# First two wide projection blocks in alternate quarters, key and value tiles turned on the way through memory, no barrier between the two stages

### Which function is being tuned?

```python
h = _rmsnorm(x, norm_w)
q_a, k_a, v_a, z_a, q_i, k_i, w_i, qkv_b, z_b, a_b, b_b = _split_proj(h @ w_in)
o_a = _dsa_attention(q_a, q_i, w_i * IDX_SCALE, k_all, v_all, ki_all, P)   # index scores, top-k, softmax
o_a = o_a * jax.nn.silu(z_a)
conv_out = jax.nn.silu(_causal_conv(qkv_b, conv_state, conv_w))
q_b, k_b, v_b = jnp.split(conv_out, ...)                                   # q and k are l2-normed
g = -jnp.exp(a_log) * jax.nn.softplus(a_b + dt_bias); beta = jax.nn.sigmoid(b_b)
o_b, s_new = _gated_delta(q_b, k_b, v_b, g, beta, delta_state, CHUNK)
#   per chunk: m = I + strict(kb k^T * decay); sol = m^-1 [v*beta, kb*exp(gc)]; then a scan over chunks
o_b = _rmsnorm(o_b, gnorm_w) * jax.nn.silu(z_b)
y = x + jnp.concatenate([o_a, o_b], axis=-1) @ w_out
```

### Which lines change?

- The quarters of blocks 0 and 1 run in the order 0a 1a 0b 1b 0c 0d 1c 1d. Seven quarters are split while x arrives, where it was four.
- VectorE adds all 16 squares into one total, and TensorE multiplies that by ones once.
- The first three late narrow blocks are computed between the last eight wide blocks, into one bank.
- Each convolved key and value block, and the two blocks of attention values, are turned in squares of 32 by VectorE and stored to memory so that they lie with tokens first; the heads load them so and TensorE doesn't turn them. GpSimd also writes the inverse's diagonal blocks turned, and they are stored and loaded a second time.
- The two stages are in one program block for each engine; semaphores take the place of the barrier. The schedule of the heads is placed anew.

The diff, cut, and without its changes of indentation:

```diff
+FIRST_PIECES = [(0, 0), (1, 0), (0, 1), (1, 1), (0, 2), (0, 3), (1, 2), (1, 3)]
     for j in range(H):
+        order += [early[j]] if j in early else []
         order += [("conv", H + j, C_B + (2 * H + j) * P)]
-        FIRST_CHUNKS = (0, 1, 6, 10)
+        FIRST_CHUNKS = (0, 1, 6, 8, 10, 12, 14)
...
-                def sum_squares(pair):
-                    pe.wait_ge(paired, pair + 1)
+            def sum_squares():
+                pe.wait_ge(added, KT - 1)
                     for g, (a, b) in enumerate(GROUPS):
-                        last = pe.matmul(rel_bank[g][:, 0:b - a], ones, square_pairs[pair % 2][:, a:b], start=pair == 0, stop=pair == KT // 2 - 1)
+                    pe.matmul(bank[sum_banks[g]][:, 0:b - a], ones, square_total[:, a:b], start=True, stop=True).then_inc(summed, 1)
...
+            def add_squares(k):
+                dve.wait_ge(squared, k + 1)
+                if k > 1:
+                    dve.wait_ge(added, k - 1)
+                V.tensor_tensor(square_total, x[0] if k == 1 else square_total, x[k % XS], ALU.add).then_inc(added, 1)
...
+                if kind == "late":
+                    pe.wait_ge(sums_out, 1)
+                    out = bank[LATE_BANKS[BLOCKS[s][1]]][:, BLOCKS[s][1] * OWN:(BLOCKS[s][1] + 1) * OWN]
...
-                pe.wait_ge(narrow_out, len(NARROW))
-                pe.wait_ge(sums_out, 1)
-                for n in range(EARLY_LATE):
-                    for c in range(NCH):
-                        late_chunk(pe, n, c, bank[LATE_BANKS[n]][:, 0:OWN], own, late_raw, late_loaded, late_steps_done)
...
+            def store_natural(act, n, of, tail, stored):
+                for b in range(P // BLOCK):
+                    rows = slice(b * BLOCK, (b + 1) * BLOCK)
+                    to = scratch["natural"][n, 0:NT, :, rows].rearrange("n (b t) f -> t (n b) f", t=BLOCK)
+                    act.dma_start(to, of[rows, 0:SEQ].rearrange("t (b f) -> t b f", f=BLOCK)).then_inc(stored, 16)
+                    act.dma_start(scratch["natural"][n, NT, 0:DEC_T, rows], tail[(b + 1) * BLOCK - DEC_T:(b + 1) * BLOCK, 0:BLOCK]).then_inc(stored, 16)
...
                 def wide_conv(j):
...
                     convolve(ybuf[:, :], cbuf, H + j, CONV_OUT, convolved)
+                if j:
+                    dve.wait_ge(nat_stored, 16 * NAT_STORES * j)
+                V.transpose(ynat[:, 0:SEQ], ybuf[:, 0:SEQ])
+                V.transpose(ynat[:, SEQ:], ybuf[:, CONV_OUT - BLOCK:]).then_inc(y_turned, 1)
...
 # heads, GpSimd and SyncE
+                    pool.tensor_copy(block_a[:, :, :], block_t[:, :, :].rearrange("p r c -> p c r")).then_inc(inverted.sem, 1)
+                    sp.dma_start(scratch["block_u"].rearrange("t b r c -> (t b) r c"), block_a[:, :, :]).then_inc(inverse_out.sem, 16)
+                    for b in range(DIAGS):
+                        sp.dma_start(U16[rows, :, rows], scratch["block_u"][0:NT, b, :, :].rearrange("t r c -> r t c")).then_inc(t16_loaded.sem, 16)
 # heads, TensorE
-                    of = [keys(h, n, t) for t in range(2 * i, min(2 * i + 2, TILES)) for n in range(2)]
-                    for k, tile in enumerate(of):
-                        last = pe.transpose(quad(turn_bank("N_turn", h, i))[:, k, :], tile, ident)
+                    for k in range(OWN_TILES):
+                        last = pe.transpose(quad(turn_bank("N_turn", h, i))[:, k, :], queries(h, k), ident)
-                            last = pe.transpose(quad(turn_bank("V_turn", h, n))[:, i, :], vT[:, kv, t * P:(t + 1) * P], ident)
-                        last = pe.transpose(quad(f_banks(h, "first")[g % 2])[:, t - lo, :], T16[:, t, :], ident)
```

More of the change, by code:

```diff
@@ L39 @@
 CONV = 4
+BLOCK = 32
+NAT_STORES = 2 * P // BLOCK
 C_Q, C_K, C_V, C_Z = 0, 1024, 1280, 1536
@@ L233, in project_window @@
         dve_step, masks_ready, convolved, oconvolved, silued = map(sem, ["dve_step", "masks_ready", "convolved", "oconvolved", "silued"])
-        FIRST_CHUNKS = (0, 1, 6, 10)
-        pieces = []
-        for s, (kind, j, _) in enumerate(BLOCKS):
+        FIRST_CHUNKS = (0, 1, 6, 8, 10, 12, 14)
+        pieces = [("wide", *piece) for piece in FIRST_PIECES]
+        for s, (kind, j, _) in list(enumerate(BLOCKS))[2:]:
             pieces += [("wide", s, c) for c in range(NCH)] if s in WIDE else [("narrow", s, 0)]
@@ L270, in steps_when_used @@
         def steps_when_used(m):
-            w, c = divmod(m, NCH)
+            w, c = chunk_of(m)
+            if w < 2:
+                return sum(3 if c == NCH - 1 else 1 for _, c in FIRST_PIECES[:m + 1])
             return 6 * w + (c + 1 if c < NCH - 1 else 6)
@@ L280, in stored_number @@
             return narrow_of(s) - 8
[L282 to L323, removed]
-                    for c in range(NCH):
[L325 to L342, removed]
-                    else:
[L344 to L383, removed]
-                for m in range(NCH, NCH * len(WIDE)):
-                    if m == NCH * max(w for w, s in enumerate(WIDE) if s <= pieces[GATES_LOAD - 4][1]):
-                        pool.wait_ge(masks_ready, 2)
-                        pool.memset(abT[:, TOK:], 0.0).then_inc(gates_cleared, 1)
-                    low_part(m)
-            @block.scalar
-            def _(act):
-                def high_part(m):
-                    s, c = WIDE[m // NCH], m % NCH
-                    n = s * NCH + c
-                    act.wait_ge(raw_loaded[slot(n)], 16 * (n // RAW + 1))
-                    if m >= 2:
-                        act.wait_ge(wide_steps, steps_when_used(m - 2))
-                    nc.scalar.activation(wH[m % 2][:, :, :], raw[slot(n)][:, :, :], ACT.Copy).then_inc(high_ready, 1)
-                def wide_store(s):
-                    kind, j, _ = BLOCKS[s]
-                    w = wide_of(s)
-                    act.wait_ge(evacuated, 3 * (w + 1))
-                    act.dma_start(scratch["wide"][w, :, 0:TOK], flat).then_inc(wide_stored, 16)
-                    to = io["idx_T"] if kind == "keys" else io["kv_T"][j]
-                    act.dma_start(to, flat[0:ID if kind == "keys" else P, OWN_FROM:TOK]).then_inc(extra_stored, 16)
-                def last_three(n, of, prompt_end):
-                    ends = of[:, prompt_end - HIST:prompt_end - HIST + 2 * DEC_T].rearrange("p (e t) -> p e t", e=2)[:, :, 0:HIST]
-                    nc.scalar.activation(own_tails[:, n, :, :], ends, ACT.Copy)
-                def wide_finish(s):
-                    w = wide_of(s)
-                    act.wait_ge(convolved, w - FIRST_CONV + 1)
-                    nc.scalar.activation(ybuf[:, :], ybuf[:, :], ACT.Silu).then_inc(silued, 1)
@@ new lines, in project_gpsimd, with low_part @@
+        def project_gpsimd(pool):
+            def low_part(m):
+                w, c = chunk_of(m)
+                pool.wait_ge(high_ready, m + 1)
+                pool.tensor_tensor(wL[m % 2][:, :, :], raw[slot(chunk_number(WIDE[w], c))][:, :, :], wH[m % 2][:, :, :].bitcast(F32), ALU.subtract).then_inc(low_ready, 1)
+            for k in range(KT):
+                if k == 0:
+                    low_part(0)
+                pool.wait_ge(window_low, k + 1)
+                pool.tensor_tensor(own[:, k, :], hH[:, k, TOK - OWNX:].bitcast(F32), hL[:, k, TOK - OWNX:].bitcast(F32), ALU.add).then_inc(own_whole, 1)
+                if k and k in FIRST_CHUNKS:
+                    low_part(FIRST_CHUNKS.index(k))
+            for m in range(len(FIRST_CHUNKS), NCH * len(WIDE)):
+                if m == NCH * max(w for w, s in enumerate(WIDE) if s <= pieces[GATES_LOAD - 4][1]):
+                    pool.wait_ge(masks_ready, 2)
+                    pool.memset(abT[:, TOK:], 0.0).then_inc(gates_cleared, 1)
+                low_part(m)
+            pool.wait_ge(wide_steps, 6 * len(WIDE))
+            for place in (*R["natk"], R["natv"]):
+                pool.memset(place[:, NT, :], 0.0).then_inc(nat_cleared, 1)
@@ new lines, in narrow_finish, with relu @@
+            def narrow_finish(s):
+                j, n = BLOCKS[s][1], stored_number(s)
+                act.wait_ge(oconvolved, j + 1)
+                nc.scalar.activation(oy[n % 2][:, :], oy[n % 2][:, :], ACT.Silu).then_inc(silued, 1)
+                count[0] += 1
+                act.wait_ge(silued, count[0])
+                act.dma_start(scratch["own"][j, :, :], oy[n % 2][:, :]).then_inc(own_stored[n % 2], 16)
+            def relu(u):
+                kind, hd, half = units[u]
+                act.wait_ge(rel_done, u + 1)
+                if u >= 2:
+                    act.wait_ge(acc_done, u - 1)
+                rows, width = (P, 512) if kind == "prompt" else (DEC_T, LS)
+                nc.scalar.activation(relued[u % 2][0:rows, 0:width], rel_bank[u % 3][0:rows, 0:width], ACT.Relu).then_inc(relu_done, 1)
@@ new lines, in project_scalar @@
+            square(KT - 1)
+            for i, (kind, s, c) in enumerate(pieces):
+                before = pieces[i - 1] if i else None
+                if i == len(FIRST_CHUNKS) - 1:
```

(149 more changed lines are left out.)

1004 lines of the change are left out of this document (502 added, 502 removed).

### What did one profiled run look like?

One profiled execution on the slowest core, in us unless ns is written; L12 is line 12 of the kernel. 1 busy time (PEld: TensorE's weight loads), 2 busy tenths in 40 slices (PEclk: granted clock), 3 DMA queues, 4 the chain that ended last, 5 costly groups with the idle time before them and its releaser, 6 DMA issues. The chain is left out here.

```text
span 1126.0 us, 18862 instructions; the slowest of 8 cores (1103.8 to 1126.0 us)
## 1 busy us (share of the span) xinstructions
PE 1036.9 (92%) x7503; PEld 969.4 (86%) x7503; DVE 534.8 (47%) x988; ACT 311.8 (28%) x770; POOL 306.8 (27%) x445
## 2 busy tenths in 40 slices
PE   4987999999999999999999679899999997898996
PEld 4787767899999999999999568799898896688896
DVE  4740044325888888433443204335545555753323
ACT  5710133211111111112211025425425336331102
POOL 3510011121111221222222022661554554540001
PEclk9999999999999999999999869899999998999999
DMA  7538601423344444322123756554344412137831
GB/s 215 183 105 197 167 29 31 97 61 97 97 104 106 108 104 101 83 78 71 67 70 98 173 139 165 167 172 123 107 101 132 127 50 63 32 88 228 246 130 42
DMA packets 80316, 128.20 MB, mean 114 GB/s; under 512 B 28236, under 2 KB 34900, under 8 KB 80100
## 3 DMA queue, kind: packets, MB, share of 16 engines
q1 hardware_dynamic: 63444, 93.54, 30.4%
q10 hardware_dynamic: 16784, 33.46, 10.6%
HBM read 111.30 MB, written 15.66 MB: 113 GB/s over the span
## 5 line engine op out<-in xcount | busy, mean ns | idle before, releaser
L548 PE MATMUL big<-hH,wL 128*128 128x344 f32 (+1 forms) x960 | 312.3, 325 | 3.8 <-POOL wL L376 3.8
L550 PE MATMUL big<-hH,wH 128*128 128x344 f32 (+1 forms) x960 | 309.4, 322 | 0.0
L549 PE MATMUL big<-hL,wH 128*128 128x344 f32 (+1 forms) x960 | 308.4, 321 | 0.0
L548 PEld LDWEIGHTS big<-hH,wL 128*128 128x128 f32 x960 | 181.4, 189 | 8.7 <-POOL wL L376 4.9
L549 PEld LDWEIGHTS big<-hL,wH 128*128 128x128 f32 x960 | 181.5, 189 | 0.1
L550 PEld LDWEIGHTS big<-hH,wH 128*128 128x128 f32 x960 | 181.4, 189 | 0.0
L376 POOL TENSOR_TENSOR wL<-late_raw,wH 128x512 fp32r<-128x512 f32 x56 | 75.5, 1349 | 319.2 <-ACT wH L400 319.2
L913 PE MATMUL big<-own,late_raw 128*128 128x144 f32 x768 | 116.3, 300 | 24.6 <-DMA late_raw<-in_w_in 22.8
L913 PEld LDWEIGHTS big<-own,late_raw 128*128 128x128 f32 x768 | 105.6, 201 | 30.4 <-DMA late_raw<-in_w_in 24.3
L687 DVE TENSOR_TENSOR region<-big,inv_rms 128x344 f32<-128x344 f32 (+1 forms) x47 | 24.0, 518 | 178.5 <-PE big L550 164.4
L1401 ACT ACTIVATE window<-big 128x512 f32<-128x512 f32 (+3 forms) x125 | 59.7, 485 | 170.8 <-PE big L1634 46.9
(11 more groups left out here) (280 smaller groups left out, 1712.4 us busy)
## 6 DMA issues: line engine op xcount, KB each, us to landing
late_raw<-in_w_in SPq DMA_DIRECT2D x114, 256.0 KB, 4.7
late_raw<-in_w_in ACTq DMA_DIRECT2D x81, 256.0 KB, 3.4
region<-in_w_in SPq DMA_DIRECT2D x49, 256.0 KB, 4.6
window<-in_w_out SPq DMA_DIRECT2D x18, 512.0 KB, 8.0
wide_scratch<-region ACTq DMA_DIRECT2D x16, 521.5 KB, 5.7
region<-in_x_T SPq DMA_DIRECT2D x16, 520.0 KB, 5.3
window<-wide_scratch SPq DMA_DIRECT2D x10, 521.5 KB, 4.5
region<-in_w_out SPq DMA_DIRECT2D x10, 512.0 KB, 8.1
```

Of the source, the lines that this page charges most:

```text
L548: pe.matmul(o, wL[m % 2][:, k, :], hH[:, kk, a:b], start=first, stop=False)
L549: pe.matmul(o, wH[m % 2][:, k, :], hL[:, kk, a:b], start=False, stop=False)
L550: last = pe.matmul(o, wH[m % 2][:, k, :], hH[:, kk, a:b], start=False, stop=end)
```

### How long did it take before?

| | |
|---|---|
| median of 3 runs | 1122.05 us |
| profiled execution | 1127.82 us, span of its slowest core 1126.0 us |
| spans of all cores | 1103.8 to 1126.0 us |
| TensorE busy | 1036.9 us (92%) |
| VectorE, ScalarE, GpSimd busy | 534.8, 311.8, 306.8 us |
| DMA | 128.20 MB, 80316 packets, 28236 of them under 512 B |
| TensorE busy in 0 to 20, 20 to 40, 40 to 60, 60 to 80 us | 6.24, 17.95, 19.13, 17.86 us |
| TensorE busy in 620 to 640, 640 to 660 us | 14.38, 10.93 us; granted clock 0.94, 0.64 |
| TensorE busy, 700 to 800, 800 to 900, 900 to 1000 us | 92.23, 97.25, 86.72 us |

### Faster or slower?

Run time went up by 1.3%.

The changed kernel takes 1136.66 us (median of 20 runs), the kernel before 1124.16 us in as many runs beside it. The ratio is 1.0134, 95% interval 1.011 to 1.0157: slower by 1.3%, about 15 us, where 1061 us had been forecast. The profiled execution of the changed kernel took 1135.49 us, its slowest core (0) 1133.3 us.

What follows compares the result with a forecast made beforehand. The prediction took TensorE to set the order in all three places: 1122 - 15 (start) - 25 (meeting) - 22 (heads) = 1060 us. It forecast 1061 us, between 1038 and 1092 us.

Steps and rivals of the forecast that it cites:

- the stores: Stores of turned blocks: 18 times 4,096 pieces of 128 bytes, eight more ScalarE issues for each; nothing taken off.
- The rival: Small pieces choke DMA queues; 16 conv blocks wait some 5 us each (80 us); near 1140 us; slower had 0.07.
- The longer chain of the inverse: In the heads, twice as many small transfers from the inverse to its first use; nothing taken off.
- The start: Up to the first narrow block: 13 us less of ones matmuls, short waits for x filled; 15 us less.
- The meeting: Three narrow blocks behind the last wide one, 630 to 670 us, placed between wide blocks: 25 us less.
- The transposes: In the heads, about 226 TensorE transposes go, 37 us of busy time; counted as 22 us less.

### Why was the prediction wrong?

**The main cause: the stores were priced in the DMA engines, and cost on ScalarE's sequencer.** The prediction listed the pieces of 128 bytes and the eight issues for each block, and took off nothing for them, since TensorE hardly waited on ScalarE before and the DMA engines were at 0.2 to 0.46. Both readings were true of the kernel before and said nothing of this load. ScalarE also splits the weights in a high and a low part for TensorE. While it issues nine DMAs in 6.6 us, the split of the next weights stands behind them. TensorE's waits for the split grew from 0.3 to 16.5 us, and one of 14.9 us came up behind the last wide block, where an issue took up to 3.8 us. With two large stores in place of the eight the kernel took 0.988 of the kernel before (0.9783 to 0.9977), where the changed one takes 1.0134. With the stores as they are but issued by SyncE, which computes nothing in this kernel, it took 0.992 (0.9891 to 0.9948). That is 28 and 24 us of a loss of 15, so this cause alone turns the sign. In the second of these runs SyncE also took over the wait for VectorE's turned values ahead of the stores. That wait can't be the main part: it stayed with ScalarE in the run with two large stores, and there 2.2 us of the 16.5 were left.

**The rival named the right piece with the wrong mechanism.** The prediction's strongest counter-case had the small pieces choke the DMA queues, each of 16 blocks waiting some 5 us for its weights, and the time end near 1140 us; the time was 1136.66. That the numbers agree is luck: 80 us of such waits were meant to eat up the gains, and they didn't occur. But with every small piece still moved, and only the issuer changed, the loss went. And TensorE waited for a split only four times: 7.1 and 4.4 us at the two blocks of attention values, and 4.9 us in two waits at the convolved blocks, whose issues mostly fit in the slack. The pieces do matter in one way: with eight stores of long rows in place of the small pieces the kernel took 0.9959, and the median issue fell from 644 to 319 ns.

**The longer chain of the inverse was counted as nothing, and cost 15 us.** The prediction named "twice as many small transfers" on the path from the inverse to its first use and gave them no price. Without the store and the eight loads of the turned blocks the kernel took 0.9997 of the kernel before (0.9957 to 1.0036), and TensorE's 12.9 us of waits on the block loads went. In the first head the eight issues took 3.6 us on SyncE, ahead of the eight loads that TensorE's next step needs.

**The start was put at 15 us and gave 4.** The sum of squares did leave TensorE, 14.6 us of matmuls. But VectorE now makes 15 full additions of 1.2 us or more beside 16 splits of 1.3 to 1.5 us: it was busy 19.95 of 20 us from 30 to 50 us, and the last slice of x was split at 58.6 us where it had been 51.2 (medians of the eight cores, as below). The estimate took only the rate of the loads as the bound. With VectorE adding only 16 columns of most squares the first narrow block began at 73.8 us, where the changed kernel has 80.2 and the kernel before 84.7. So VectorE was about 6 of the 10 us that were missed. What held the rest isn't shown; the granted clock from 30 to 50 us was 0.83 and then 0.79, where it had been 1.00. In the kernel's time this run showed no gain clear of noise (1.0104, 1.0011 to 1.0197).

**The meeting went as forecast on the core it was read from, and gave half of that on the others.** Forecast was 25 us less of the 40, with the weights of the narrow blocks arriving under other work. On core 7, the slowest before, last wide matmul to first transpose had been 36.9 us; it is 3.1 us now on every core, and the three narrow blocks cost some 12 us between the wide ones: 22 us less. But core 7 had waited 16.1 us for late weights there, and core 0 only 8.3. The median of the eight cores was 27.9 us, so there it is 13 us less. The mechanism was right, the price was that of one core.

**The transposes were about right in size, and hidden.** Forecast was 22 us. The heads took 457.8 us before and 462.9 after (medians of the cores; 459.3 and 472.9 on the slowest). With the large stores, without the turned blocks and with short additions, they took 436.8 us (441.5 on the slowest), 18 to 21 us under the kernel before: the gain was there and the waits above covered it. This is less firm than the rest. That run leaves the turned blocks out, its keys are nearly zero, the schedule of the heads was placed anew with the change, and the heads took 458.6 us in the run with short additions alone, which doesn't touch them: some 4 us lie between executions.

So the forecast failed mainly in leaving costs off the sum: 31 us of waits behind ScalarE's issues, 13 on the blocks, and 11 that the start didn't give. These are 55 of the 76 us between forecast and measured time; the rest was not taken apart, beyond the 12 us that the meeting missed by the medians. The granted clock added to the waits (0.962 for the span instead of 0.974 on the two slowest cores). From 200 to 245 us on core 0, with two of the waits for the split, it was 0.89, and 1.00 with the stores issued by SyncE; there matmuls took 0.49 us instead of 0.32 for 4.5 us behind the first wait. What the clock cost over the whole kernel was not tried by itself.

The Trainium skill, in DMA: Bandwidth & Descriptors, section Issuing engines are not separate DMA queues, says that issuing from several engines saves only the sequencer's time to initiate a DMA, which is "usually small relative to the DMA itself". The trace agrees: an issue of the turned rows took 0.64 us at the median, and 3.2 us went by from issue to landing. With the stores issued by SyncE all packets stayed and only the issuing moved. What counted here was not the issue against its own DMA, but against the split that stood behind it: 24 us of the kernel. The same page of the Trainium skill, in Why small descriptors are slow, puts the cost of small pieces in the DMA engines; the runs here show besides that an issue of them took twice as long on the sequencer.

### What carries over to other kernels?

A DMA issue is an instruction of its engine: multiply its row's mean by the count, and ask what stands behind it in that engine's order, above all where the engine feeds TensorE. Idle time that ends with "issue" as its releaser is where to look, and the rows of the engine's sequencer (ACTq) tell how much of it is issues: 6.6 of 9.3 us at the first wait here. And when work leaves the bottleneck for another engine, add it to what that engine does in the same stretch, not to its share of the span: VectorE was at 49% of the span and at 100% of the stretch that mattered.

### What was not expected of the hardware?

On ScalarE's sequencer an issue of 32 rows in 128-byte pieces took 644 ns at the median where 32 rows of 4 KB took 319 ns, and 128 rows of 4 KB in one store hardly more, 330 ns. The tails of 2 KB behind them took 586 ns behind the small pieces (up to 3.75 us) and 382 ns behind the long rows (up to 1.26 us). Moving the eight stores to SyncE left their issue times about the same (739 and 563 ns at the median).
